# A gap of 32 bytes ahead of the conv, attention and feed-forward operands

## The diff under test

One allocation of 8 float32 a partition, 32 bytes, that nothing reads or writes. All that is laid out behind it lies 32 bytes higher: `conv` and `x_op`, then `conv_op` and `diagonals`, the attention tensors over the same addresses, and `hidden`. They begin on a multiple of 64 bytes with it, and 32 bytes past one without it.

```diff
         const = sb("const", [P, 3])
 
 
+        sb("edge", [P, 8])
         conv_mem = ExitStack()
         conv = sb("conv", [P, KD, T], stack=conv_mem)
         x_op = sb("x_op", [P, KD, T], stack=conv_mem)
```

## The program it belongs to

```python
for i in range(DEPTH):                       # DEPTH = 2, D = 2048, F = 5504, SEQ = 256
    h = rms_norm(x, norm_mix[i])
    if i % 2 == 0:   # h @ w_in (D x 2D), GLU, causal conv of 31, layer norm, silu, @ w_out (D x D)
        mix = conformer_conv(h, ...)
    else:            # h @ w_qkv (D x 3D), rotary, two softmaxes a head, rms norm, @ w_o (D x D)
        mix = diff_attention(h, ...)
    x = x + mix
    h = rms_norm(x, norm_ffn[i])
    g = causal_dwconv(h @ w_gate, dw, dw_b)  # D x F, conv of 3
    x = x + (silu(g) * (h @ w_up)) @ w_down  # D x F, then F x D
return rms_norm(x, norm_final)
```

## Baseline

| what | value |
|---|---|
| time, median of 3 | 2231.43 us |
| time of the profiled execution | 2228.43 us |
| its span | 2226.5 us |
| TensorE matmul (PE) busy | 2179.7 us (98%) |
| VectorE (DVE) busy | 1605.0 us (72%) |
| ScalarE (ACT) busy | 991.4 us (45%) |
| HBM traffic | 177 GB/s over the span |
| matmuls on hidden | 1376 of 512 columns, 1376 of 256 columns |

### One profiled run, no edit

The page is one execution under the profiler, slowest core; times in us unless marked ns, Lnnn a source line. Parts: engine busy times, 40 slices in busy tenths (PEclk is TensorE's granted clock), DMA queues, the critical chain, the costliest instruction groups (busy, mean ns, idle before and its releaser), DMA issues.

```text
span 2226.5 us, 36151 instructions
## 1 busy us (share of the span) xinstructions
PE 2179.7 (98%) x12078; PEld 1897.6 (85%) x12078; DVE 1605.0 (72%) x2695; ACT 991.4 (45%) x1450; POOL 32.9 (1%) x50
## 2 busy tenths in 40 slices
PE   7999799999999999999999999999999999999998
PEld 7888688888888888888888877888888888888887
DVE  7999977777777776555688866777777777764553
ACT  3000455444444444444444544454444444444443
POOL 5000000000000000000000000000000000000000
PEclk9999999999999999999999999999999999999999
DMA  7545466766667666767666555567766666767663
GB/s 200 154 135 148 113 170 180 195 187 188 188 187 189 187 186 178 189 183 190 185 186 181 170 170 151 150 176 192 188 188 188 189 187 189 187 181 188 184 177 114
DMA packets 742334, 393.60 MB, mean 177 GB/s; under 512 B 6472, under 2 KB 732530, under 8 KB 742258
## 3 DMA queue, kind: packets, MB, share of 16 engines
q1 hardware_dynamic: 742016, 392.92, 64.9%
q10 hardware_dynamic: 272, 0.09, 0.0%
HBM read 390.89 MB, written 2.10 MB: 177 GB/s over the span
## 4 chain that ended last, share of the span: by engine, by line
PE 95%; SPq 2%; DVE 2%; ACT 1%; issue 1%; DMA 0%; ACTq 0%; DVEq 0%
PE acc L1263 54%; PE acc L1268 27%; PE acc L1307 9%; PE acc L1489 1%; PE acc L1491 1%; PE acc L1490 1%; SPq L297 1%; PE aux L1500 0%; DMA sb_stage<-in_conv_w_in 0%; PE aux L1447 0%; PE aux L1359 0%; SPq L344 0%; ACT sb_conv L529 0%; DVE sb_heads_op L744 0%; PE aux L1315 0%
## 5 line engine op out<-in xcount | busy, mean ns | idle before, releaser
L730 DVE TENSOR_TENSOR sb_w_lo<-sb_stage,sb_w_hi 128x1024 fp32r<-128x1024 f32 (+2 forms) x696 | 830.4, 1193 | 409.2 <-ACT sb_w_hi L446 396.9
L1263 PE MATMUL acc<-sb_normed,sb_w_hi 128*128 128x512 f32 x3264 | 1027.4, 396 | 0.0
L446 ACT ACTIVATE sb_w_hi<-sb_stage 128x1024 fp32r<-128x1024 f32 (+2 forms) x696 | 718.0, 1033 | 577.8 <-PE acc L1268 526.0
L1268 PEld LDWEIGHTS acc<-sb_normed,sb_w_lo 128*128 128x128 f32 x3264 | 613.2, 188 | 144.9
L1268 PE MATMUL acc<-sb_normed,sb_w_lo 128*128 128x256 f32 x3264 | 641.3, 278 | 0.0
L1263 PEld LDWEIGHTS acc<-sb_normed,sb_w_hi 128*128 128x128 f32 x3264 | 497.6, 189 | 0.6
L1263 PE MATMUL acc<-sb_hidden,sb_w_hi 128*128 128x512 f32 x1376 | 434.8, 396 | 0.0
L1268 PEld LDWEIGHTS acc<-sb_hidden,sb_w_lo 128*128 128x128 f32 x1376 | 258.4, 188 | 60.5
L1268 PE MATMUL acc<-sb_hidden,sb_w_lo 128*128 128x256 f32 x1376 | 277.5, 281 | 0.0
L1307 PE MATMUL acc<-sb_x_op,sb_stage 128*128 128x256 f32 x1024 | 223.9, 379 | 1.9 <-DMA sb_stage<-in_conv_w_in 1.9
L1307 PEld LDWEIGHTS acc<-sb_x_op,sb_stage 128*128 128x128 f32 x1024 | 194.3, 190 | 28.5 <-issue 2.2
(11 more groups left out here) (170 smaller groups left out, 1337.2 us busy)
## 6 DMA issues: line engine op xcount, KB each, us to landing
sb_stage<-in_ffn_w_gate SPq DMA_DIRECT2D x86, 1024.0 KB, 5.9
sb_stage<-in_ffn_w_up SPq DMA_DIRECT2D x86, 1024.0 KB, 5.9
sb_stage<-in_ffn_w_down SPq DMA_DIRECT2D x64, 1024.0 KB, 6.1
sb_stage<-in_attn_w_qkv SPq DMA_DIRECT2D x48, 1024.0 KB, 5.7
sb_stage<-in_conv_w_in SPq DMA_DIRECT2D x32, 1024.0 KB, 6.1
sb_stage<-in_ffn_w_down SPq DMA_DIRECT2D x32, 704.0 KB, 4.9
sb_stage<-in_conv_w_out SPq DMA_DIRECT2D x16, 1024.0 KB, 6.1
sb_stage<-in_attn_w_o SPq DMA_DIRECT2D x16, 1024.0 KB, 6.1
```

The source lines that it names most:

```text
L446: nc.scalar.activation(w_hi[:, (2 * first + h) % PIECES, 0:size], stage[:, first % STAGES, off:off + size], ACT.Copy).then_inc(hi_ready, 1)
L730: nc.vector.tensor_tensor(w_lo[:, slot, 0:size], stage[:, first % STAGES, off:off + size], w_hi[:, slot, 0:size].bitcast(F32), ALU.subtrac ...
L1263: nc.tensor.matmul(acc[:, bank, :], w_hi[:, slot, q * P:(q + 1) * P], operand[:, k, :], start=begin, stop=False, skip_group_check=True)
L1268: return nc.tensor.matmul(acc[:, bank, T:2 * T], w_lo[:, slot, q * P:(q + 1) * P], operand[:, k, 0:T], start=False, stop=end, skip_group_c ...
```

## Measured

About level: a run takes 0.33% less time than it did.

The changed kernel takes 2223.22 us (median of 7 runs, 2221.83 to 2224.81), the kernel before beside it 2231.04 us (7 runs, 2228.74 to 2232.01). The ratio is 0.9967, with a 95% interval of 0.9955 to 0.9978: between 5 and 10 us faster. The profiled execution of the changed kernel took 2223.99 us with a span of 2222.2 us.

A forecast was written before the change was run, and what follows sets the result against it. The prediction took TensorE's stream of products to bound the kernel where the change acts. Of a possible 5.6 us (2225.8 us) it expected about 2: 2231.4 - 2 = 2229.4 us, range 2225.2 to 2232.8 us.

The forecast's parts named there:

- bound by TensorE's stream: Where the change acts: 95% of the chain of waits is PE, busy all the time at the full granted clock.
- VectorE would not notice the move: VectorE's 128x1024 tensor_tensor: 1224 ns into aligned w_lo, 1225 ns into misaligned conv, so alignment gives nothing there.
- The step that failed: Matmuls on the moved operands: alignment given somewhat under half a chance of owning the gap, so about 2 us expected.
- one count: Matmuls on conv_op: 230 in 40 us, 173.9 ns each, 0.6 ns over normed though misaligned, taken to suggest another cause.
- The shorter weight pieces of the down projection: Down projections: offered as another cause of the 1.8 ns by which matmuls on hidden exceed normed; no separate chance.
- The gain if the place was the cause: Bound: 5.0 us on hidden plus 0.6 x 1024 ns on conv_op and heads_op, 5.6 us, giving 2225.8 us.
- a start off a multiple of 64 bytes: Operands of the moved region: misalignment might cost 1.8 ns a matmul on hidden; somewhat under half a chance.
- The low end of the range: Whole kernel: fastest time in the predicted range, 2225.2 us.
- the strongest way to the other side: Reads of hidden share other memory banks with transfers and VectorE: 1.8 ns more per matmul, 2236.4 us; slower by over 0.2%, 0.05.

## Looking back

### Why the prediction was wrong

The main cause of the measured outcome: the gap changed the distance between the rows that TensorE streams and its weight tiles, from 32 bytes short of a multiple of 256 to a multiple, and TensorE then starts its matmuls on `hidden`, `conv_op` and `heads_op` closer together. The two down projections went from 241.70 to 239.78 us and from 247.60 to 245.66 us, the steady parts of the two output projections by 0.67 us each, in all 5.2 us. With `hidden` alone moved, the down projections gave their whole 3.9 us and the kernel took 2225.0 us. With the weights moved instead, `hidden` ran at the changed kernel's rate, 239.77 us for the first down projection, at an address that is no multiple of 64. So it is the distance, and the multiple of 64 is by the way.

Point by point:

- That the kernel is bound by TensorE's stream, and that nothing but its rate could give time, was right for the stages: 571 matmuls in 100 us of the down projection became 577 and 576, at the same clock.
- That VectorE would not notice the move was right: 1225 ns before, 1226 ns after for its 128x1024 operation on `conv`.
- The step that failed was to hold it more likely than not that the place has nothing to do with the slower matmuls on `hidden`, and so to take about 2 us of a possible 5.6 us, giving 2229.4 us. It leaned on one count: 230 matmuls on `conv_op` in 40 us, read as 173.9 ns each and only 0.6 ns over `normed`, although `conv_op` was misaligned as well. That count holds two matmuls that had begun before the window; 228 began in it, and from start to start they are 176.0 ns apart. The same surplus of two or three weighs less in the windows of 100 us, which the comparison took for `normed` and `hidden`. Over the last 14 chunks `conv_op` ran at 175.8 ns, 1.6 ns over the 174.2 of `normed` and as slow as `hidden` at 175.7, and with the change it ran at 174.3.
- The shorter weight pieces of the down projection, offered in its place, were not the cause: with the same pieces the rate on `hidden` became that of `normed`, 174.3 against 174.2 ns.
- The gain if the place was the cause was put at 5.6 us at most, and the stages gave 5.2 us. That the sum is so near is in part luck: the matmuls on `hidden` were put at 5.0 us and gave 3.9, those on `conv_op` and `heads_op` were put at 0.6 us and gave 1.3.
- The cause itself, a start off a multiple of 64 bytes, was wrong too. `normed` moved off its multiple of 64 got faster, 477.47 instead of 479.75 us for a gate and up stage. `normed` lies at a multiple of 256 bytes from the weight tiles as well as on a multiple of 64, so its comparison with `hidden` could not tell the two apart.
- The low end of the range, 2225.2 us, was two microseconds above what was measured, 2223.22. The 5.2 us of the stages alone give 2231.0 - 5.2 = 2225.8 us, which the range held. An estimate of the further 2.6 us, from the means of all executions with a span on record, 32 of the kernel before and 7 of the changed one: time outside the span fell from 2.5 to 1.8 us, and the mean granted clock rose from 0.9932 to 0.9940, which is 1.9 us of a span of 2228 us. Of the 7.6 us between the two means that leaves 5.0 us, next to the 5.2 of the stages. Neither part is shown to come from the gap. The kernels with gaps at other places had mean clocks of 0.9928 to 0.9936, on both sides of the kernel before. The time outside the span was 1.8 us in every execution of five of these six kernels too, and why is open.
- Traffic of other engines as a cause, the strongest way to the other side, is not borne out. Sorted by whether VectorE and ScalarE are both busy, both idle or one of them, two 512-column matmuls on `hidden` start 231.7 to 233.6 ns apart in the mean before and 232.9 to 233.1 ns after, two of 256 columns 117.5 to 118.1 ns before and 114.6 to 115.3 ns after. The transfers ran at 188 GB/s in both.

On the reading of the two operands, the Trainium skill says, in "TensorE: Matmul & The Clock Gate", section "Step-by-step: what each phase is for", that TensorE has one port to on-chip memory for the streamed operand and another for the weights, so that loading the next weights takes no read bandwidth from the running matmul. If the two reads never met, their distance would be expected not to matter. The runs here show that it does: with the weights alone moved against their operands, a gate and up stage went from 479.75 to 477.47 us. Whether the two reads meet in some other part of the memory, or something else makes the distance count, no run here shows.

What stays open beside the mechanism is the size of the grid, since 32 bytes short of a multiple of 256 (175.7 ns on `hidden`) and 96 bytes past one (175.0 ns on `normed`) were each tried on other operands. Open, too, is why the down chunks at distance 32 alternate between 14.92 and 15.19 us, when chunks of `normed` and `conv_op` at that distance all run at the fast rate. Their chunks have 16 tiles and those of `hidden` 43; that this odd number flips the rhythm is a guess and was not tried.

### What to carry to other kernels

In a stage that TensorE's stream bounds, the place of the streamed operand against the weight tiles is worth a sweep in steps of 32 bytes: here 1.0 to 1.8% of the stage lay between the worst distance and the best (175.0 and 173.3 ns on `normed`, 175.8 and 172.7 on `conv_op`), at no cost in work. Don't stop at "aligned": on `conv_op` distance 0 was the third of four. Nor is one distance best for every loop: 32 bytes beat 0 on `normed` and `conv_op`, but not on `hidden` (240.86 against 239.78 us for the first down projection), and it lost on the value projection (111.87 against 110.11 us). And compare rates over whole stages, by the starts of matmuls, not by counts in a 40 us window, before a difference of half a per cent is used as evidence.

### What the runs showed of the hardware

- The rate of back-to-back float32r matmuls followed the distance between streamed row and weight tile, at full granted clock and with no wait: on `conv_op` 175.8, 174.3, 173.5 and 172.7 ns a matmul at 32 bytes short of a multiple of 256 and at 0, 32 and 64 past one. On `normed` 96 past gave 175.0 ns. Other distances were not tried.
- Plain float32 matmuls of 256 columns did not follow it: from the 257th to the 1024th matmul on `x_op` the conv's input projection took 175.04 us in all eight kernels, at distances between `x_op` and `stage` of 96, 0, 32 and 64 bytes past a multiple of 128.
- At equal distance the rate was equal at other addresses, with `w_hi` itself at two places 32 bytes apart: 239.78 and 239.77 us for the down projection, 477.47 us in both kernels with `normed` 32 past.
- The rhythm within a round changes, too. On `normed` at distance 0 two 512-column matmuls start 232.9 ns apart and two of 256 columns 114.6 ns; at distance 32 it is 226.7 and 117.5 ns, the long ones faster and the short ones slower.
- For the value projection, where the roles of the two operands are exchanged, distance 0 was the best of the three tried: 110.11 us, and 111.87 and 112.19 us with `normed` moved by 32 and by 96 bytes against `w_hi`.
